# Hybrid decoder step: the merged sum is rounded into the branch rows' buffers, and the second cache's copy moves to the local projections

**Trace summary.** One profiled execution on the slowest core, in us unless ns is written; L12 is line 12 of the kernel. 1 busy time (PEld: TensorE's weight loads), 2 busy tenths in 40 slices (PEclk: granted clock), 3 DMA queues, 4 the chain that ended last, 5 costly groups with the idle time before them and its releaser, 6 DMA issues. The chain is left out here.

```text
span 2660.7 us, 57943 instructions
## 1 busy us (share of the span) xinstructions
PE 2325.4 (87%) x24650; PEld 2070.1 (78%) x24650; DVE 1200.7 (45%) x1898; ACT 1003.3 (38%) x1550; POOL 189.5 (7%) x282
## 2 busy tenths in 40 slices
PE   3977898998998899999849778889989988999998
PEld 2967887686887587999848677876868876879998
DVE  4464433353677543332345644323536675432333
ACT  1531223553665543222124222235536656432221
POOL 0002310200110000000000022102001100000000
PEclk9988899999999999999979888999999989989999
DMA  4224233076233086756132332320852330956651
GB/s 149 64 68 156 69 110 106 1 245 231 70 91 100 1 231 182 262 178 229 70 107 79 99 110 77 117 90 12 281 192 70 92 90 1 267 181 234 217 209 54
DMA packets 266355, 345.46 MB, mean 130 GB/s; under 512 B 31092, under 2 KB 224727, under 8 KB 264505
## 3 DMA queue, kind: packets, MB, share of 16 engines
q1 hardware_dynamic: 244232, 328.03, 38.5%
q10 hardware_dynamic: 21856, 13.63, 1.9%
HBM read 322.56 MB, written 102.68 MB: 160 GB/s over the span
## 5 line engine op out<-in xcount | busy, mean ns | idle before, releaser
L409 PE MATMUL ps<-x_hi,w_hi 128*128 128x272 f32 x2304 | 689.0, 299 | 50.8 <-DVE w_lo L389 44.2
L409 PE MATMUL ps<-x_hi,w_lo 128*128 128x272 f32 x2304 | 677.5, 294 | 0.0
L409 PE MATMUL ps<-x_lo,w_hi 128*128 128x272 f32 x2304 | 676.4, 294 | 0.0
L409 PEld LDWEIGHTS ps<-x_hi,w_hi 128*128 128x128 f32 x2304 | 447.4, 194 | 66.9 <-DVE w_lo L389 34.6
L389 DVE TENSOR_TENSOR w_lo<-ring,w_hi 128x1024 fp32r<-128x1024 f32 (+4 forms) x194 | 254.4, 1327 | 485.1 <-ACT w_hi L379 462.8
L409 PEld LDWEIGHTS ps<-x_lo,w_hi 128*128 128x128 f32 x2304 | 447.8, 194 | 0.8
L409 PEld LDWEIGHTS ps<-x_hi,w_lo 128*128 128x128 f32 x2304 | 446.6, 194 | 0.0
L379 ACT CAST w_hi<-ring 128x1024 fp32r<-128x1024 f32 (+4 forms) x194 | 214.1, 1126 | 169.2 <-PE ps L445 60.5
L458 PE MATMUL ps<-w_hi,x_hi 128*128 128x256 f32 (+1 forms) x480 | 136.7, 285 | 13.9 <-DVE x_lo L2805 13.9
L458 PE MATMUL ps<-w_hi,x_lo 128*128 128x256 f32 (+1 forms) x480 | 137.0, 285 | 0.0
L458 PE MATMUL ps<-w_lo,x_hi 128*128 128x256 f32 (+1 forms) x480 | 135.9, 283 | 0.0
(11 more groups left out here) (386 smaller groups left out, 4194.3 us busy)
## 6 DMA issues: line engine op xcount, KB each, us to landing
ring<-in_w_in_dram SPq DMA_DIRECT2D x44, 1024.0 KB, 5.3
ring<-in_w_in_dram SPq DMA_DIRECT2D x62, 512.0 KB, 3.9
c_rows<-in_cache_c_kv_dram SPq DMA_DIRECT2D x40, 768.0 KB, 12.5
out_c_kv_sample_dram<-in_cache_c_kv_dram SPq DMA_DIRECT2D x16, 1524.0 KB
pages_early<-in_cache_b_k_dram SPq DMA_DIRECT2D x80, 256.0 KB, 3.5
pages_early<-in_cache_b_v_dram SPq DMA_DIRECT2D x80, 256.0 KB, 7.0
c_rows<-in_cache_c_kv_dram SPq DMA_DIRECT2D x32, 384.0 KB, 9.9
pages_more<-in_cache_b_k_dram SPq DMA_DIRECT2D x32, 256.0 KB, 3.4
```

Of the source, the lines that this page charges most:

```text
L409: last = pe.matmul(o[:, half, 0:HALF], self.w[w][:, i % 2, k, c * P:(c + 1) * P], self.x[x][:, k, half * HALF:(half + 1) * HALF], start=(k ...
```

**Starting point.**

| what | before |
|---|---|
| time, median of 3 runs | 2660.73 us (2657.52 to 2665.22) |
| profiled execution, its own time | 2662.33 us |
| span of the profile | 2660.7 us |
| TensorE matmul busy | 2325.4 us (87%) |
| VectorE busy | 1200.7 us (45%) |
| ScalarE busy | 1003.3 us (38%) |
| GpSimd busy | 189.5 us (7%) |
| mean granted TensorE clock | 0.945 |

**Computes.**

```python
def trunk_layer(x, ...):
    xn = rms_norm(x, lp['norm_w'])
    pa, za, b_qkv, zb, c_qkv, zc, m = _split(xn @ lp['w_in'], IN_SIZES)
    ya = rwkv7_mix(pa, ...) * silu(za)               # branch A, 512 wide
    yb = sweep_queries(_sb_block, ...) * silu(zb)    # branch B, 512 wide
    cq, ck, cv = c_qkv                               # three groups of windows
    for g in range(3):
        k_g = concatenate([c_bufs[g][:, :, 0], ck[:, :, g]], axis=1)
        v_g = concatenate([c_bufs[g][:, :, 1], cv[:, :, g]], axis=1)
        keep = min(C_WINDOWS[g], k_g.shape[1])
        new_c.append(stack([k_g[:, -keep:], v_g[:, -keep:]], axis=2))
    yc = sweep_queries(_dilated_block, ...) * silu(zc)   # branch C, 384 wide
    gm = sigmoid(m).reshape(b, t_len, 3, 1024)
    merged = gm[:, :, 0] * (ya @ w_br_a) + gm[:, :, 1] * (yb @ w_br_b) + gm[:, :, 2] * (yc @ w_br_c)
    return x + merged @ w_out, ...
```

**Modification.** The rounded parts of `merged` go to the first 8 k-tiles of `y_hi` and `y_lo`, which held branches A and B, in place of `x_hi` and `x_lo`; the last branch chunk (C) reads only tiles 8 to 10. Six of the eight k-tiles are split right after the weights of the last branch chunk (n == 10), once the last chunk of branch B is done. The last two are split on ScalarE after the second `w_out` chunk's `w_hi`, as before, and on VectorE ahead of that chunk's `w_lo`. The second cache's copy leaves the RWKV stage and is issued one DMA for every third unit of the windows stage's projections, on the queue that loads their weights.

```diff
             def renew(self, x_renewed, x):
-                self.x_renewed, self.x_seen = x_renewed, 0
+                self.x, self.x_renewed, self.x_seen = x, x_renewed, 0
...
     with nc.Block() as block:
-        @block.sync
-        def _(sp):
-            e.keep_cache(sp, 1)
-
         @block.tensor
...
             for n, (g, p, which) in enumerate(C_UNITS):
                 e.load_chunks(sp, first + n + RING, first + n + RING + 1)
+                if n % 3 == 2 and n < 3 * DEC_BATCH:
+                    e.keep_cache(sp, 1, [n // 3])
...
-            split.renew(x_lo)
+            split.renew(x_lo, y_split)
             for n in range(*PLAN["out"]):
                 split.token_products(pe, n)
...
+            def merged_hi(k):
+                a.wait_ge(merge_done, k + 1)
+                a.copy(y_split[0][:, k, :], merged[:, k, :]).then_inc(x_hi, 1)
+
             for n in range(12):
                 u = u0 + 4 * n
                 take(u, ACT.Sigmoid)
                 take(u + 1, ACT.Sigmoid)
                 split.weights_hi(a, 2 * n + 2)
                 split.weights_hi(a, 2 * n + 3)
-            a.wait_ge(e.products_done, UNITS_AFTER[a1 - 2])
-            for k in range(KT):
-                a.wait_ge(merge_done, k + 1)
-                a.copy(split.x[0][:, k, :], merged[:, k, :]).then_inc(x_hi, 1)
+                if n == 10:
+                    a.wait_ge(e.products_done, UNITS_AFTER[a1 - 3])
+                    for k in range(KT - 2):
+                        merged_hi(k)
+            for k in range(KT - 2, KT):
+                merged_hi(k)
             for i in range(out0 + 2, out0 + 4):
                 split.weights_hi(a, i)
...
+            def merged_lo(k):
+                v.wait_ge(x_hi, k + 1)
+                v.tensor_tensor(y_split[1][:, k, :], merged[:, k, :], y_split[0][:, k, :].bitcast(F32), ALU.subtract).then_inc(x_lo, 1)
+
...
                     u += 4
+                    if n == 11:
+                        for k in range(KT - 2, KT):
+                            merged_lo(k)
                     split.weights_lo(v, 2 * n + 3)
-            v.wait_ge(merge_done, 8)
-            for k in range(KT):
-                v.wait_ge(x_hi, k + 1)
-                v.tensor_tensor(split.x[1][:, k, :], merged[:, k, :], split.x[0][:, k, :].bitcast(F32), ALU.subtract).then_inc(x_lo, 1)
+                    if n == 10:
+                        for k in range(KT - 2):
+                            merged_lo(k)
             v.wait_ge(x_in, 16 * 5)
```

More of the change, by code:

```diff
@@ L362, in parts, with renew @@
                 return [slice(n * j, n * j + n) for j in range(FIRST_PARTS)]
-            def renew(self, x_renewed):
-                self.x_renewed, self.x_seen = x_renewed, 0
+            def renew(self, x_renewed, x):
+                self.x, self.x_renewed, self.x_seen = x, x_renewed, 0
             def free(self, eng, i):
```

**Effect.** New time over old: 0.9862, so faster.

The changed kernel takes 2622.68 us (median of 4 runs, 2620.59 to 2628.80) against 2659.27 us: ratio 0.9862, 95% interval 0.9839 to 0.9885. That is 36.6 us less, where 10.7 us were forecast. The profiled execution took 2622.95 us, its span is 2621.4 us.

A forecast was written before the change was run, and what follows sets the result against it. The prediction took TensorE to be bound by the split of merged where the merge hands over to the w_out products. From 2660.7 it took 10.9 us for the split and about 0 for the copy: 2650 us, range 2643 to 2659.

The forecast's parts named there:

- the split of `merged`: Where the merge hands over to the w_out products: last k-tile ready 5.4 us earlier, 10.9 us in two layers.
- in the RWKV stage it delayed nothing that I can see, so leaving it brings about 0: RWKV stage: the second cache's copy was said to delay nothing visible there, so moving it out gains about 0.
- still the gate: End of merge: ScalarE held by the second w_out chunk until its copy ends at 2594.0; two k-tiles split after it.
- A weight load behind a copy in the projections: Projections: a weight load queued behind a moved copy should land in about 9 us, against 3.9 us before.
- no stall: Projections: 15 us between a chunk's issue and use, splitting takes 2 to 3, so no stall expected, at most 3 us.
- the strongest way to the other side: Projections: loads queue behind copies beyond the slack; 16 stalls of 1.3 us, 20.8 us, give about 2671 us; slower given 0.08.

**Why the prediction was wrong.**

**The main cause.** Most of the gain came from taking the second cache's copy out of the RWKV stage, where the copy had made TensorE wait for its own program. With that move alone the kernel took 2630.6 us against 2661.3, 30.7 us less, ratio 0.9894 (0.9871 to 0.9917); with the split of `merged` alone 2651.4, ratio 0.9964 (0.9950 to 0.9978).

**The step that failed: "in the RWKV stage it delayed nothing that I can see, so leaving it brings about 0".** This term of the sum was put at nothing only because no delay was seen; measured alone it is the 30.7 us above. Between the two traces layer 1 gains 16.1 us up to the end of that stage, and layer 2 gains 13.7 us up to the end of stick-breaking's projections, just behind it: 29.8 in all. The step looked for a wait that names a DMA and found none. But the waits were in the trace of the kernel before: TensorE stood for "issue", for nothing that the profile shows, 3.20, 5.97 and 2.40 us at the inversion products of layer 1, between 205 and 235 us, just while the copy kept the DMA engines full. Over the whole run such waits at those products came to 21.3 us. A wait without a releaser, at an engine that then stops with every other one (no engine computed from 217 to 222 us), was read as nothing.

**What happens there.** The program comes through the DMA engines too, on a queue of its own, in blocks of about 16 KB. Beside the copy 3 blocks came in 25 us; with the copy gone, 6 in the same 25 us. TensorE ran exactly 125 matmuls, with 125 weight loads and 6 semaphore instructions, between two stops, and went on 1.25 to 1.49 us after the next block was in, at each of the three stops. The Trainium skill's page "Runtime: NRT & Kernel Launch", section "Instruction fetch mechanics", says that a program is refilled in blocks of 16 KiB, 256 instructions, while the one before runs, and that this is mostly hidden. Both sizes agree with the trace, 16,384 bytes and 125 + 125 + 6 instructions; hidden the loading was not at the inversion products beside the copy.

**Why the same copy is free in the projections.** There TensorE started 346 matmuls in 50 us; at the inversion products, clear of the copy, 1550 in 50 us. A block of 125 matmuls so lasts about 18 us in the one place and 4 us in the other, and in the projections 10 blocks came in 180 us, with the copies there. Beside the copy in the RWKV stage the blocks that TensorE waited for started 8.7 to 10.4 us apart: 18 us cover that, 4 do not. This reason is read from the rows; no run changed the length of a block alone. The lead over the kernel before stayed at 16.1 and 15.9 us across that part of layer 1. That the copy must leave this stage, and not only its burst, was shown: with the same eight DMAs spaced about 12 us apart inside the stage the kernel was a little slower than before, 2665.3 us against 2659.6 (ratio 1.0016, 1.0004 to 1.0027). That it is the length of the copy's packets alone was ruled out: with packets of 4.1 KB instead of 48.8 KB the longest wait halved, but only 6.2 us came back (ratio 0.9982, 0.9968 to 0.9995, which is 1.3 to 8.5 us).

**The clock took a part.** After the stop of 5.97 us the granted clock was 0.56 over the next 6.5 us, near its lower level of 1.2 GHz, and 125 matmuls took 6.4 us that had taken 3.96 at full clock. That is 2.4 of the 4.5 us by which the 16.1 us of layer 1 exceed the 11.6 us of stops. Behind the third stop it was low again (first TensorE's busy us and matmuls, third from the end the granted clock):

```profile
231.30:236.00 4.70, 4.69 (x107) 4.68 (x108) 1.50 (x4) 0.37 (x1) 0.73 (x1) 0.64 0.01 3
```

At 125 in 3.96 us these 107 matmuls would have taken 3.4 us, an estimate that adds 1.3 us; the last 0.8 of the 4.5 is not accounted for.

**What was right: the split of `merged`.** The prediction put it at 5.4 us in each layer, 10.9 in all. Alone it gave 9.9 us, and its interval, 5.9 to 13.3, holds the forecast. How it divides between the layers the traces do not settle: with both changes layer 1 gains 3.8 us up to the end of the next norm and layer 2 6.1 from the last gate on, with the split alone it is 4.8 and 3.5. In the kernel after, the second `w_out` chunk's `w_hi` copy is still the gate, as forecast: six k-tiles are done early, two wait behind it. That the kernel came out faster was forecast for this reason, which makes about a quarter of the gain; the rest was luck.

**What was wrong beside it, without effect.** A weight load behind a copy in the projections was to land in about 9 us; the eight that came next behind a copy landed in 4.1 to 5.4, since each was issued 6.3 to 7.5 us after a copy that lands in 9.2 to 10.0. The conclusion, no stall, held, though with a wrong landing time behind it, and the strongest way to the other side, 16 stalls at those loads, did not come.

**What stays open.** A block of program took 0.92 to 1.48 us beside the copy and 0.93 to 1.37 without it, so by the trace's records it lost its time before its transfer began. What held it there, the queues of the DMA engines or something ahead of them, was not separated; with short packets in the copy about a fifth of the cost came back. The Trainium skill's page "DMA: Bandwidth & Descriptors", section "Queues, rings and completion order", says that each DMA engine changes between queues only after a whole packet; the halving of the longest wait with short packets agrees, if a packet of that page is a packet of the profile, which no run shows; the 8.0 us of stops that remained in layer 1 are not explained by it.

**What to carry to other kernels.**

Try bulk copies that nobody waits for beside long matmuls, not beside stretches of many short instructions: there the engine's own program is a transfer with a deadline, here one block for each 4 us. A wait that the profile gives to "issue", at a time of full DMA engines and after the same number of instructions each time, may be a wait for program; compare the instruction queue's packets in that stretch with those of a quiet one, and see whether each stop ends just behind one. Here neither spacing the copies out nor shortening their packets was a substitute for moving them.

**What the runs showed of the hardware.**

A copy from HBM to HBM cut into 192 rows that lie one behind the other went out in the same 256 packets of 48.8 KB as one cut into 16; only rows with gaps between them (every second one of 4,064 bytes) gave short packets. Eight copies of 1524 KB at once and the same eight spaced out cost TensorE about as much: 11.6 and 13.5 us of "issue" at the inversion steps of layer 1, the second in the slowest of ten executions. TensorE's program came in blocks of 16,384 bytes, 256 instructions, and TensorE started again 1.25 to 1.49 us after a late block was in.
